# Banded and differential attention of a hybrid trunk: two loops made one, with a banded unit that holds a head of each key group

## The chip, the cores and the metric

The kernel runs on one core of one Trainium2 chip. The metric is the device time of one execution in microseconds (us). Of the kernel before there are three timed executions, 5348.61, 5355.44 and 5381.36 us, with a median of 5355.44 us, and one further execution under the profiler, from which every row below comes.

## The reference, cut to what matters

Two layers of one trunk run over 640 tokens: 128 context tokens (tile t = 0) and 512 latent tokens (tiles t = 1 to 4, 128 tokens each). Each layer projects its normalised input to queries, keys and values of three parallel head groups, mixes, projects back, and ends in a large channel mixer with 16,384 single-neuron experts. Two of the head groups matter here.

```
banded (B): 8 query heads, 2 key groups of 4 heads each, width 64
  context tile: s = q k^T / 8 over the tile's own 128 keys
  latent tile:  s over the cached 128 keys and the tiles t-1, t, t+1, masked to |i-j| <= 128
  p = softmax([s, sink_h]) without its last column ; out = p v
differential (C): 4 heads, each with two maps of width 32
  s_c = q_c k_c^T / sqrt(32) over 128 keys (context tile) or 512 + 128 keys (latent tiles)
  a = softmax(s_1) - lam * softmax(s_2) ; out = a v
```

A row's maximum is taken off before the exponential in both. A third group, an mLSTM matrix memory (A), follows in the program; its output and those of B and C lie side by side in one tile for the output projection.

## The kernel before, in words

The program is written engine by engine: each engine has its own list of instructions and runs it strictly in the order in which it is written, and semaphores tie the lists together. Nothing is scheduled by a planner, so the order of the calls in the Python text is the order on the chip. TensorE (PE) writes into eight PSUM banks, four that VectorE (DVE) empties (`vbank`, a ring of four) and four that ScalarE (ACT) empties (`sbank`, a ring of four). A writer opens a bank by waiting until the reader has emptied what was written into it four fills earlier, and the reader takes the banks in the order in which they were filled.

In each layer, after the projection and the rotary step, the attention runs as two stages with a barrier of PE, DVE and ACT between them and one behind.

- The **banded stage** has 20 units (t, g, pp), that is tile, key group and pair of heads. Line numbers are those of the profile. For a unit PE computes the scores of two heads of one key group (`scores`, L574: L581 for the context tile; L584 against the cached keys and L585 against the band for a latent tile). Both heads read the same 64 partitions. DVE adds the mask and copies (L920), appends the sink (L1050), takes the row maximum by an own instruction (L1052) and negates it (L1054); ACT takes the exponential with a row sum (L1585); PE transposes the weights block by block (`turn`, L596); ACT copies them out (L1595); PE multiplies with the values (`mixed`, L613); DVE takes the reciprocal (L1060) and scales into the output (L920). In the tiles 1 and 4 a unit has three blocks of 128 keys (cache and two tiles), in 2 and 3 four, in the context tile one. PE's order in an iteration is turn(u), mixed(u-1), scores(u+2).
- The **differential stage** has 20 units (t, h), tile and head. PE computes the two maps' scores (`c_score`, L631: L642 for the context tile, L647 with 512 keys and L651 with 128 for a latent tile; the two maps lie on different groups of 32 partitions); DVE copies them (L1088), takes the maximum (L1090), negates it (L1092); ACT takes the exponentials (L1608); DVE (`c_mid`, L1100 to L1105) takes the reciprocals and combines both maps; PE transposes (`c_turn`, L661); ACT copies (L1619); PE multiplies with the values (`c_mixed`, L676); DVE copies the output (L1111). DVE's order in an iteration is c_mid(u+1), c_finish(u-1), c_prep(u+2).

fp32 matmuls go through the engine as two instructions each, so a count of two rows in the profile is one call; a transpose is one instruction. The stage behind (A) is separated by a barrier of its own.

Of the kernel before, what the change touches and what calls it, by code (L numbers as in the profile page):

```python
# [159 lines left out]
def b_units():  # L160

    return [(t, g, pp) for t in range(NT) for g in range(2) for pp in range(2)]
# [31 lines left out]
def hybrid_step(nc, io):  # L194
    with ExitStack() as ctx:
# [88 lines left out]
        c_s = HT[:, H0:H0 + 2560].rearrange("p (s i n) -> p s i n", s=2, i=2)  # L284
        c_at = HT[:, H0 + 2560:H0 + 2560 + 1280].rearrange("p (s n) -> p s n", s=2)
# [152 lines left out]
        def _(pe):  # L438
# [66 lines left out]
            for layer in range(DEPTH):  # L505
# [68 lines left out]
                def scores(u):  # L574
                    t, g, pp = units[u]
                    r = slice(64 * g, 64 * g + 64)
                    for i in range(2):
                        ps = V.open(pe)
                        q = QKT[r, 2 * pp + i, t * P:(t + 1) * P]
                        if t == 0:  # L580
                            ins = pe.matmul(ps[:, 0:P], q, QKT[r, 4, 0:P], start=True, stop=True)  # L581
                        else:
                            loc = b_local(t)
                            pe.matmul(ps[:, 0:P], q, kcb[r, :], start=True, stop=True)  # L584
                            ins = pe.matmul(ps[:, P:P + P * len(loc)], q, QKT[r, 4, loc[0] * P:(loc[-1] + 1) * P],  # L585
                                            start=True, stop=True)
                        V.close(ins)
# [12 lines left out]
                def mixed(u):  # L600
                    t, g, pp = units[u]
                    nb = b_keys(t) // P
                    pe.wait_ge(sca_drained, turned[u])
                    ps = V.open(pe)
                    for i in range(2):
                        for b in range(nb):
                            if t == 0:
                                v = PR[:, 0, BV + 64 * g:BV + 64 * g + 64]
                            elif b == 0:
                                v = vcb[:, 64 * g:64 * g + 64]  # L610
                            else:
                                v = PR[:, b_local(t)[b - 1], BV + 64 * g:BV + 64 * g + 64]
# [12 lines left out]
                mixed(len(units) - 1)  # L625
                barrier()

# [52 lines left out]
                c_score(0)  # L680
                c_score(1)
                for u in range(len(cu)):
                    c_turn(u)
                    if u >= 1:
                        c_mixed(u - 1)
                    if u + 2 < len(cu):
                        c_score(u + 2)
                c_mixed(len(cu) - 1)
# [213 lines left out]
        def _(v):  # L902
# [41 lines left out]
            for layer in range(DEPTH):  # L944
# [93 lines left out]
                def prep(u):  # L1038
                    t, g, pp = units[u]
                    nk = b_keys(t)  # L1040
                    s = b_s[:, u % 2]
                    h = 4 * g + 2 * pp
# [7 lines left out]
                    v.tensor_scalar(s[:, :, nk:nk + 1], ROWS[:, R_SINK + h:R_SINK + h + 2].unsqueeze(2), 8.0, None, ALU.mult)  # L1050
                    v.drain()
                    v.tensor_reduce(bmax[:, u % 4, :], s[:, :, 0:nk + 1], AX_X, ALU.max)  # L1052
                    v.drain()
                    v.tensor_scalar(bmax[:, u % 4, :], bmax[:, u % 4, :], -0.125, None, ALU.mult).then_inc(b_scores, 1)  # L1054

                def finish(u):
                    t, g, pp = units[u]
                    h = 4 * g + 2 * pp
# [4 lines left out]
                    V.give(tt(MIX[:, t, MB + 64 * h:MB + 64 * h + 128].rearrange("p (i c) -> p i c", i=2),  # L1063
                              ps[:, 0:128].rearrange("p (i c) -> p i c", i=2),
                              brec[:, u % 4, :].unsqueeze(2).broadcast_to([P, 2, 64]), ALU.mult))

                prep(0)
                prep(1)
                for u in range(len(units)):
                    if u >= 1:  # L1070
                        finish(u - 1)
                    if u + 2 < len(units):
                        prep(u + 2)
                finish(len(units) - 1)
                barrier()

# [36 lines left out]
                c_prep(0)  # L1113
                c_prep(1)
                c_mid(0)
                for u in range(len(cu)):
                    if u + 1 < len(cu):
                        c_mid(u + 1)
                    if u >= 1:
                        c_finish(u - 1)  # L1120
                    if u + 2 < len(cu):
                        c_prep(u + 2)
                c_finish(len(cu) - 1)
# [368 lines left out]
        def _(a):  # L1492
# [49 lines left out]
            for layer in range(DEPTH):  # L1542
# [46 lines left out]
                exps(0)  # L1589
                exps(1)  # L1590
                for u in range(len(units)):
                    nk = b_keys(units[u][0])
                    for i in range(2):
                        ps = S.take(a)
                        S.give(a.activation(b_et[:, u % 2, i, 0:nk], ps[:, 0:nk], ACT.Copy))  # L1595
                    if u + 2 < len(units):
                        exps(u + 2)
                barrier()


# [11 lines left out]
                c_exp(0)  # L1612
                c_exp(1)
                for u in range(len(cu)):
                    nk = c_keys(cu[u][0])
# [159 lines left out]
        def _(sp):  # L1775
# [15 lines left out]
            for layer in range(DEPTH):  # L1791
                ph = 5 * layer
# [41 lines left out]
                sp.wait_ge(phase_done, 3 * (ph + 4))  # L1834
# [14 lines left out]
                sp.wait_ge(phase_done, 3 * (ph + 5))  # L1849
# [129 lines left out]
```

## Time and profile before

| what | value |
|---|---|
| median of three executions | 5355.44 us (5348.61 to 5381.36) |
| the profiled execution | 5313.35 us, of which the span of its core is 5311.5 us |
| busy share of PE, DVE, ACT in the span | 94 %, 56 %, 30 % |
| banded and differential stage, layer 0 | from 335.6 to 568.3 us of the span |
| banded and differential stage, layer 1 | from 2974.2 to 3214.4 us of the span |

The two stages are under a tenth of the span; the rest is mostly the channel mixer, in which PE is busy throughout. "Busy" of a pipelined engine says that instructions are in flight, not that it runs at its peak. PEclk is the granted share of TensorE's clock: 1.00 is its level of 2.4 GHz and 0.50 its level of 1.2 GHz; a mean between them is a mixture in time. The chain of waits is the chain of work that ended last, followed back from the end: what stands in it is what the time waited for.

### The profile page before, as it was taken

The page shows a single profiled execution, that of the slowest core. Times are in us where ns is not written, and L with a number is a line of the kernel's source. Part 1 is how long each engine was busy: PE and PEld are TensorE (multiplying, and loading weights), DVE is VectorE, ACT ScalarE, POOL GpSimd, SP SyncE. Part 2 cuts the span into 40 slices and gives each one's busy share as a digit, 9 for nine tenths or more (in the row PEclk, how much of TensorE's full clock was granted, in tenths as well). Part 3 has the DMA queues.
Part 4 walks back from the last instruction along what each step waited for, and adds up shares of the span by engine and source line. Part 5 has one row for each costly group of instructions (what it writes and reads, how often), then busy time and mean ns, then how long its engine had stood idle before and what let it go on. Part 6 is the DMA issues. An engine that isn't in the chain of part 4 may idle for free.

```text
span 5311.5 us, 71254 instructions
## 1 busy us (share of the span) xinstructions
PE 4981.1 (94%) x27494; PEld 4327.9 (81%) x27494; DVE 2961.6 (56%) x6964; ACT 1604.0 (30%) x2520; POOL 1219.8 (23%) x772
## 2 busy tenths in 40 slices
PE   8968879999999999999999787899999999999998
PEld 2956638999999998888739565499999999888887
DVE  1366731895555427777623667328955554277776
ACT  1123222333444422222211232223334444222222
POOL 0000000333222247422100000003332222474221
PEclk9966589999999999999999565899999999999999
DMA  6100021333444369888651000113334444698886
GB/s 259 57 8 1 2 91 40 120 122 114 162 159 160 149 213 309 300 295 293 218 221 61 5 1 26 67 51 120 121 114 160 160 160 161 214 309 298 297 295 208
DMA packets 275008, 812.57 MB, mean 153 GB/s; under 512 B 32008, under 2 KB 100104, under 8 KB 265224
## 3 DMA queue, kind: packets, MB, share of 16 engines
q1 hardware_dynamic: 190604, 525.10, 28.5%
q0 software_dynamic: 45056, 134.38, 7.4%
q10 hardware_dynamic: 39168, 151.01, 7.3%
q8 instruction: 73, 1.20, 0.1%
q14 instruction: 107, 0.88, 0.1%
HBM read 650.47 MB, written 159.91 MB: 153 GB/s over the span
## 4 chain that ended last, share of the span: by engine, by line
PE 87%; DVE 6%; ACT 2%; DVEq 2%; issue 1%; DMA 1%; SPq 0%; POOL 0%; ACTq 0%
PE sbank L487 11%; PE sbank L489 11%; PE sbank L488 11%; PE sbank L874 4%; PE sbank L877 4%; PE sbank L880 4%; PE vbank L874 4%; PE vbank L877 4%; PE vbank L880 4%; PE sbank L855 4%; PE vbank L513 3%; PE vbank L776 3%; DVE AR L920 2%; PE vbank L553 2%; PE vbank L552 2%; PE vbank L554 1%
## 5 line engine op out<-in xcount | busy, mean ns | idle before, releaser
L1758 POOL TENSOR_TENSOR UL<-AR,UH 128x1024 fp32r<-128x1024 f32 x256 | 626.5, 2448 | 3274.5 <-ACT UH L1525 3274.5
L487 PE MATMUL sbank<-HTH,UH 128*128 128x320 f32 x4096 | 1273.2, 311 | 15.1 <-POOL UL L1758 15.1
L488 PE MATMUL sbank<-HTL,UH 128*128 128x320 f32 x4096 | 1267.4, 309 | 0.0
L489 PE MATMUL sbank<-HTH,UL 128*128 128x320 f32 x4096 | 1267.1, 309 | 0.0
L487 PEld LDWEIGHTS sbank<-HTH,UH 128*128 128x128 f32 x4096 | 770.6, 188 | 15.5 <-issue 15.5
L488 PEld LDWEIGHTS sbank<-HTL,UH 128*128 128x128 f32 x4096 | 770.6, 188 | 0.0
L489 PEld LDWEIGHTS sbank<-HTH,UL 128*128 128x128 f32 x4096 | 770.3, 188 | 0.0
L1428 DVE TENSOR_SCALAR AR<-CON,AR 128x128 f32<-128x128 f32 x1024 | 320.7, 313 | 569.4 <-PE sbank L855 569.1
L1535 ACT ACTIVATE AR<-sbank 128x320 f32<-128x320 f32 x512 | 224.3, 438 | 1161.5 <-PE sbank L489 1161.4
L1721 ACT ACTIVATE VH<-AR 128x1024 fp32r<-128x1024 f32 x256 | 271.1, 1060 | 962.1 <-PE vbank L880 961.3
L1752 POOL DMA_INDIRECT AR<-in_v,AR x256 | 343.4, 1342 | 666.6 <-DVE AR L1321 627.3
L920 DVE TENSOR_TENSOR AR<-AR 128x512 f32<-128x512 f32 (+6 forms) x486 | 362.1, 754 | 230.7 <-DMA AR<-hidden 188.8
L1429 DVE TENSOR_SCALAR AR<-CON,AR 128x128 f32<-128x128 f32 x1024 | 457.6, 447 | 0.0
L920 DVE TENSOR_TENSOR HWL<-AR,HWH 128x512 fp32r<-128x512 f32 x256 | 177.2, 692 | 345.5 <-ACT HWH L1728 344.4
L1321 DVE SCALAR_TENSOR_TENSOR AR<-AR 128x1024 f32<-128x1024 f32 x254 | 326.2, 1284 | 27.5 <-DMA AR<-in_v,AR 4.3
L920 DVE TENSOR_TENSOR VL<-AR,VH 128x1024 fp32r<-128x1024 f32 x256 | 311.9, 1218 | 32.4 <-ACT VH L1721 32.4
L874 PE MATMUL sbank<-VH,HWH 128*128 128x512 f32 x1024 | 317.2, 391 | 9.4 <-DVE HWL L920 9.4
L877 PE MATMUL sbank<-VL,HWH 128*128 128x512 f32 x1024 | 317.0, 391 | 0.0
L880 PE MATMUL sbank<-VH,HWL 128*128 128x512 f32 x1024 | 316.5, 390 | 0.0
L877 PE MATMUL vbank<-VL,HWH 128*128 128x512 f32 x1024 | 315.3, 389 | 0.0
L874 PE MATMUL vbank<-VH,HWH 128*128 128x512 f32 x1024 | 315.2, 389 | 0.0
L880 PE MATMUL vbank<-VH,HWL 128*128 128x512 f32 x1024 | 315.2, 389 | 0.0
(223 smaller groups left out, 7613.9 us busy)
## 6 DMA issues: line engine op xcount, KB each, us to landing
AR<-in_u SPq DMA_DIRECT2D x256, 512.0 KB, 3.2
AR<-in_v SPq DMA_DIRECT2D x256, 512.0 KB, 4.6
hidden<-AR ACTq DMA_DIRECT2D x256, 320.0 KB, 2.2
gates<-AR ACTq DMA_DIRECT2D x16, 4096.0 KB, 12.4
AR<-gates SPq DMA_DIRECT2D x64, 1024.0 KB, 8.4
AR<-hidden SPq DMA_DIRECT2D x256, 256.0 KB, 8.6
AR<-in_w_ada SPq DMA_DIRECT2D x24, 2048.0 KB, 8.6
AR<-in_w_in SPq DMA_DIRECT2D x14, 1472.0 KB, 6.2
```

Of the source, the lines that this page charges most:

```text
L487: pe.matmul(ps, UH[:, b, k, :], HTH[:, k, cols], start=(k == 0), stop=False)
L488: pe.matmul(ps, UH[:, b, k, :], HTL[:, k, cols], start=False, stop=False)
L489: ins = pe.matmul(ps, UL[:, b, k, :], HTH[:, k, cols], start=False, stop=(k == KD - 1))
L874: pe.matmul(banks[2 * t + ch][:, :], HWH[:, b, rows], VH[:, b, ch * 512:(ch + 1) * 512], start=first, stop=False)
L877: pe.matmul(banks[2 * t + ch][:, :], HWH[:, b, rows], VL[:, b, ch * 512:(ch + 1) * 512], start=False, stop=False)
L880: ins = pe.matmul(banks[2 * t + ch][:, :], HWL[:, b, rows], VH[:, b, ch * 512:(ch + 1) * 512], start=False, stop=last)
L920: return v.tensor_tensor(out, a, b, op)
L1321: ins = v.scalar_tensor_tensor(ACC, VG[n % NV], hw0[:, n:n + 1], ACC, ALU.mult, ALU.add)
L1428: v.tensor_scalar(OH[:, k % 4, q, 1, :], iota, IGT[1][:, tok:tok + 1], None, ALU.is_equal)
L1429: ins = v.tensor_scalar(OH[:, k % 4, q, 0, :], iota, IGT[0][:, tok:tok + 1], IGT[2][:, tok:tok + 1], ALU.is_equal, ALU.mult)
L1752: g.indirect_dma_start(VG[n % NV], None, v_rows, bass.IndirectOffsetOnAxis(ap=eidx[:, n:n + 1], axis=0))\
L1758: g.tensor_tensor(UL[:, b % 2, :, :], UR[b % 2], UH[:, b % 2, :, :].bitcast(F32), ALU.subtract)\
```

## The change

The two loops become one loop over 20 pairs of a banded and a differential unit, on PE, DVE and ACT alike, and the barrier between them goes (the counts of barriers that SP waits for follow). PE's order in an iteration becomes turn(u), scores(u+2), c_turn(u), c_score(u+2), mixed(u-1), c_mixed(u-1); DVE's becomes prep(u+2), c_mid(u+1), c_prep(u+2), finish(u-1), c_finish(u-1).

A banded unit is now (t, j): head j of key group 0 and head j of key group 1, so that its two score matrices lie on different halves of the partitions. `scores` opens both banks first and issues the matmuls alternating between the halves. The row maxima stay as they are. The scratch of the differential stage moves, since both stages now hold theirs at once: its scores go to columns of the projection tile that are no longer read, its transposed weights to the work area.

```diff
 def b_units():
-    return [(t, g, pp) for t in range(NT) for g in range(2) for pp in range(2)]
+    return [(t, j) for t in range(NT) for j in range(4)]
...
+        c_s = PR[:, 1:NT, BQ:BQ + 640].rearrange("p (s i) n -> p s i n", s=2)
+        c_at = work(0, 1280).rearrange("p (s n) -> p s n", s=2)
...
                 def scores(u):
-                    t, g, pp = units[u]
-                    r = slice(64 * g, 64 * g + 64)
-                    for i in range(2):
-                        ps = V.open(pe)
-                        q = QKT[r, 2 * pp + i, t * P:(t + 1) * P]
...
+                    t, j = units[u]
+                    ps = [V.open(pe)]
+                    V.filled.n += 1
+                    ps.append(V.open(pe))
+                    V.filled.n -= 1
+                    half = [slice(64 * g, 64 * g + 64) for g in range(2)]
+                    q = [QKT[r, j, t * P:(t + 1) * P] for r in half]
...
+                        for g, r in enumerate(half):
+                            pe.matmul(ps[g][:, 0:P], q[g], kcb[r, :], start=True, stop=True)
+                        for g, r in enumerate(half):
+                            V.close(pe.matmul(ps[g][:, P:P + P * len(loc)], q[g],
+                                              QKT[r, 4, loc[0] * P:(loc[-1] + 1) * P], start=True, stop=True))
...
-                scores(0)
-                scores(1)
-                for u in range(len(units)):
-                    turn(u)
-                    if u >= 1:
-                        mixed(u - 1)
-                    if u + 2 < len(units):
-                        scores(u + 2)
-                mixed(len(units) - 1)
-                barrier()
...
+                for u in range(2):
+                    scores(u)
+                    c_score(u)
+                for u in range(len(units)):
+                    turn(u)
+                    if u + 2 < len(units):
+                        scores(u + 2)
                     c_turn(u)
-                    if u >= 1:
-                        c_mixed(u - 1)
                     if u + 2 < len(cu):
                         c_score(u + 2)
+                    if u >= 1:
+                        mixed(u - 1)
+                        c_mixed(u - 1)
...
                 for u in range(len(cu)):
+                    if u + 2 < len(cu):
+                        prep(u + 2)
                     if u + 1 < len(cu):
                         c_mid(u + 1)
-                    if u >= 1:
-                        c_finish(u - 1)
                     if u + 2 < len(cu):
                         c_prep(u + 2)
+                    if u >= 1:
+                        finish(u - 1)
+                        c_finish(u - 1)
```

On PE, in the latent tiles, a banded iteration before reads as follows (units with four blocks: scores of two heads one after the other, the transposes, then the values of the unit before):

```order
L584 MATMUL vbank<-AR 128x128
L585 MATMUL vbank<-AR 128x384
L584 MATMUL vbank<-AR 128x128
L585 MATMUL vbank<-AR 128x384
L596 MATMUL sbank<-CON,AR 128x128 x8
L613 MATMUL vbank<-AR 128x64 x8
```

Now one iteration of PE holds both kinds of unit. L652, L638, L642 and L667 are the differential transposes, scores and values, L616 the banded values, L599 the banded transposes, L587 and L589 the banded scores:

```order
L652 MATMUL sbank<-CON,AR 128x128 x5
L638 MATMUL vbank<-AR 128x512 x2
L642 MATMUL vbank<-AR 128x128 x2
L616 MATMUL vbank<-AR 128x64 x8
L667 MATMUL vbank<-AR 128x64 x5
L599 MATMUL sbank<-CON,AR 128x128 x8
L587 MATMUL vbank<-AR 128x128 x2
L589 MATMUL vbank<-AR 128x384 x2
```

The values of both kinds and the banded transposes now stand between the differential scores and the next banded scores.

On DVE the differential loop before read as follows (L1090 and L1092 are a unit's maximum, L1100 to L1105 the combination of the unit behind it, L1111 an output, L1088 the copies of the next scores):

```order
L1090 TENSOR_REDUCE SM<-AR 128x2
L1092 TENSOR_SCALAR SM<-SM 128x2
L1100 RECIPROCAL SM<-SM 128x2
L920 TENSOR_TENSOR SM<-SM 128x1
L1103 TENSOR_SCALAR AR<-AR,SM 128x640
L1105 SCALAR_TENSOR_TENSOR AR<-AR,SM 128x640
L1111 COPY AR<-vbank 128x64
L1088 COPY AR<-vbank 128x512 x2
```

Now an iteration of DVE begins with the mask of the banded scores (L917 with CON), the sink and the banded maximum (L1046 to L1050), then come the differential combination (L1084 to L1089), the copies and the maximum (L1072 to L1076); the two outputs (L1055 with L917, L1095) follow:

```order
L917 TENSOR_TENSOR AR<-vbank,CON 128x512 x2
L1046 TENSOR_SCALAR AR<-AR 128x2
L1048 TENSOR_REDUCE SM<-AR 128x2
L1050 TENSOR_SCALAR SM<-SM 128x2
L1084 RECIPROCAL SM<-SM 128x2
L917 TENSOR_TENSOR SM<-SM 128x1
L1087 TENSOR_SCALAR AR<-AR,SM 128x640
L1089 SCALAR_TENSOR_TENSOR AR<-AR,SM 128x640
L1072 COPY AR<-vbank 128x512 x2
L1072 COPY AR<-vbank 128x128 x2
L1074 TENSOR_REDUCE SM<-AR 128x2
L1076 TENSOR_SCALAR SM<-SM 128x2
```

Before, the combination followed directly on the maximum of the unit ahead; now two outputs and the whole banded preparation stand between.

## Rows read from the trace of the kernel before

**Rows 1.** The page: span, and TensorE's granted clock in 40 equal slices.
```profile
span 5311.5 us, 71254 instructions
PEclk9966589999999999999999565899999999999999
```
**Rows 2.** Busy time by stretch, both stages of each layer: PE, PEld, DVE, ACT, POOL, PEclk, DMA.
```profile
335.60:568.30 232.70, 206.31 (x900) 161.05 (x900) 142.39 (x352) 83.61 (x236) 0.00 (x0) 0.60 0.00 1
2974.20:3214.40 240.20, 213.45 (x900) 166.62 (x900) 142.32 (x352) 83.60 (x236) 0.00 (x0) 0.59 0.00 1
```
**Rows 3.** Chain of waits, layer 0: start us, us, engine, what, line, instructions merged.
```profile
344.65 0.72 PE vbank L584 x2
...
363.59 1.48 PE sbank L596 x6
...
378.86 1.90 PE sbank L596 x8
380.76 2.46 PE vbank L613 x12
383.22 0.72 PE vbank L584 x2
383.94 1.28 PE vbank L585 x2
385.22 0.43 PE vbank L584 x2
...
397.99 1.02 PE sbank L596 x8
399.01 1.73 PE vbank L613 x16
...
402.03 0.65 PE vbank L585 x2
...
435.62 0.58 PE vbank L642 x8
...
563.79 4.17 PE vbank L676 x20
```
**Rows 4.** Timeline of PE in the differential stage: start us, us, engine, line, shapes.
```profile
455.44 1.33 PE L661 MATMUL sbank<-CON,AR 128*128 128x128 f32 x5
...
457.01 2.08 PE L647 MATMUL vbank<-AR 32*128 32x512 f32 x4
458.88 0.63 PE L651 MATMUL vbank<-AR 32*128 32x128 f32 x2
```
**Rows 5.** Timeline of DVE in the differential stage; in brackets idle time before and releaser.
```profile
459.88 0.17 DVE L1100 RECIPROCAL SM<-SM 128x2 f32<-128x2 f32 x1 [1.80 <-ACT AR L1608]
...
461.62 0.22 DVE L1111 COPY AR<-vbank 128x64 f32<-128x64 f32 x1
461.75 0.68 DVE L1088 COPY AR<-vbank 128x512 f32<-128x512 f32 x1
```
**Rows 6.** Timeline of DVE in the banded stage, a unit with four blocks.
```profile
402.71 0.69 DVE L920 TENSOR_TENSOR AR<-vbank,CON 128x512 f32<-128x512 f32 x1 [0.18 <-PE vbank L585]
403.32 0.16 DVE L1050 TENSOR_SCALAR AR<-AR 128x2 f32<-128x2 f32 x1
...
404.93 0.16 DVE L1060 RECIPROCAL SM<-SM 128x2 f32<-128x2 f32 x1
```
**Rows 7.** Busy time by stretch around the changes of the clock, columns as in rows 2.
```profile
360.00:385.00 25.00, 25.00 (x88) 19.71 (x88) 9.38 (x22) 7.66 (x21) 0.00 (x0) 0.50 0.00 0
390.00:425.00 35.00, 35.00 (x244) 29.21 (x245) 22.59 (x52) 18.55 (x48) 0.00 (x0) 0.99 0.00 1
435.00:440.00 5.00, 1.03 (x11) 0.54 (x10) 3.43 (x16) 1.76 (x8) 0.00 (x0) 0.82 0.00 2
470.00:560.00 90.00, 81.17 (x291) 60.92 (x290) 62.89 (x137) 29.70 (x75) 0.00 (x0) 0.50 0.00 1
```
**Rows 8.** Timeline of PE in the stage behind, four calls on alternating halves.
```profile
598.41 1.23 PE L712 MATMUL vbank<-AR 64*128 64x128 f32 x8
```

More of the change, by code:

```diff
@@ L574, in scores @@
                 def scores(u):
[L575 to L587 removed]
+                    t, j = units[u]
[5 more added lines that the diff above has]
+                    q = [QKT[r, j, t * P:(t + 1) * P] for r in half]
+                    if t == 0:
+                        for g, r in enumerate(half):
+                            V.close(pe.matmul(ps[g][:, 0:P], q[g], QKT[r, 4, 0:P], start=True, stop=True))
+                    else:
+                        loc = b_local(t)
+                        for g, r in enumerate(half):
+                            pe.matmul(ps[g][:, 0:P], q[g], kcb[r, :], start=True, stop=True)
+                        for g, r in enumerate(half):
+                            V.close(pe.matmul(ps[g][:, P:P + P * len(loc)], q[g],
+                                              QKT[r, 4, loc[0] * P:(loc[-1] + 1) * P], start=True, stop=True))
                 turned = {}
@@ L600, in mixed @@
                 def mixed(u):
-                    t, g, pp = units[u]
+                    t, j = units[u]
                     nb = b_keys(t) // P
@@ L678, in c_mixed @@
                     V.close(ins)
-                c_score(0)
-                c_score(1)
-                for u in range(len(cu)):
+                for u in range(2):
[5 more added lines that the diff above has]
+                        scores(u + 2)
                     c_turn(u)
-                    if u >= 1:
-                        c_mixed(u - 1)
                     if u + 2 < len(cu):
                         c_score(u + 2)
+                    if u >= 1:
+                        mixed(u - 1)
+                        c_mixed(u - 1)
+                mixed(len(units) - 1)
                 c_mixed(len(cu) - 1)
@@ L1056, in finish @@
                 def finish(u):
-                    t, g, pp = units[u]
-                    h = 4 * g + 2 * pp
+                    t, j = units[u]
                     be_t.next(v)
@@ L1062, in finish @@
                     ps = V.take(v)
-                    V.give(tt(MIX[:, t, MB + 64 * h:MB + 64 * h + 128].rearrange("p (i c) -> p i c", i=2),
+                    V.give(tt(MIX[:, t, MB:MB + 512].rearrange("p (i h c) -> p i h c", i=2, h=4)[:, :, j, :],
                               ps[:, 0:128].rearrange("p (i c) -> p i c", i=2),
                               brec[:, u % 4, :].unsqueeze(2).broadcast_to([P, 2, 64]), ALU.mult))
-                prep(0)
-                prep(1)
-                for u in range(len(units)):
-                    if u >= 1:
[L1071 to L1075, printed above, removed]
                 cu = c_units()
@@ L1587, in exps @@
                     ins.then_inc(b_exps, 1)
[L1589 to L1598, printed above, removed]
                 cu = c_units()
@@ L1610, in c_exp @@
                     ins.then_inc(c_exps, 1)
-                c_exp(0)
-                c_exp(1)
+                for u in range(2):
+                    exps(u)
+                    c_exp(u)
                 for u in range(len(cu)):
+                    nk = b_keys(units[u][0])
+                    for i in range(2):
+                        ps = S.take(a)
+                        S.give(a.activation(b_et[:, u % 2, i, 0:nk], ps[:, 0:nk], ACT.Copy))
+                    if u + 2 < len(cu):
+                        exps(u + 2)
                     nk = c_keys(cu[u][0])
@@ L1791, in _ @@
             for layer in range(DEPTH):
-                ph = 5 * layer
+                ph = 4 * layer
                 if layer:
```

24 lines of the change are left out of this document (11 added, 13 removed).

## The prediction

> **What bounds the kernel now.** The page first: TensorE's clock is granted in full nearly everywhere, and the slices in which it is not lie at the attention of either layer [rows 1]. So the two attention stages are looked at by themselves. Together they take 232.7 us in layer 0 and 240.2 in layer 1, 472.9 us, at a mean grant of 0.60 and 0.59 [rows 2]; only there does the change put anything else on an engine. In neither does an engine's work fill the time by its count: DVE is busy 142 us, ACT 84.
>
> The chain of waits tells the two stages apart. In the banded stage nearly every piece is PE [rows 3]: transposes, values, scores, back to back. In the differential stage, which begins at 435.62, the chain alternates: DVE copies, takes the maximum, ACT does two exponentials, and only then DVE's reciprocal starts, after 1.80 us of idling [rows 5]. So there neither engine hides the other.
>
> The clock is the second thing to see. Over 360 to 385 us PE was busy for 25.00 of 25.00 us at a grant of 0.50, which is the 1.2 GHz level; after the units had gone from three to four key blocks, with PE as busy as before, it ran at 2.4 GHz from about 390 on, and it fell back in 435 to 440, when PE worked 1.03 us in 5; through the differential stage it stayed at 1.2 with PE busy 81 of 90 us [rows 7]. The same eight transposes took 1.90 us at the one level and 1.02 at the other [rows 3].
>
> **The change, part by part.** In the steady state one cycle is a serial loop between PE and DVE, which no engine's sum shows. DVE's second differential copy and what follows it release the banks; `mixed` needs the bank that the first differential copy empties. So: first copy done; PE does mixed, c_mixed, turn and the next scores; DVE, which is soon through with maximum and outputs, waits for these scores, masks them, takes their maximum, does c_mid, and copies the next differential scores. PE's c_turn and c_score lie beside DVE's part: 1.33 + 1.87 + 0.63 = 3.8 us at the low clock [rows 4] against 4.6 or more, so they cost nothing; if DVE's part became shorter than that they would.
>
> PE's part, four key blocks, at 1.2 GHz. Values, banded: 12 instructions took 2.46, so 16 take 3.28. Values, differential: 20 took 4.17, so 10 take 2.09. Eight transposes 1.90 [rows 3]. Scores: today 0.72 + 1.28 + 0.43 + 1.28 = 3.71 for two heads one after the other [rows 3]. On different halves they overlap: eight L712 instructions, four calls of 128 columns, took 1.23 us [rows 8], where one call alone takes 0.43 [rows 3]; and the two differential calls of 512 columns start 1.87 us before the next group [rows 4], while one alone would take an estimated 1.28 x 512/384 = 1.71. I take a pair as 1.10 of one call: 0.29 for the first call's extra (0.72 - 0.43), 0.43, and 1.41, so 2.13. Sum 9.40.
>
> DVE's part: an add every 0.61 us, two of them, then 1.61 from the sink to the point where the next instruction starts [rows 6], so 2.83; c_mid from 459.88 to 461.62, 1.74; the first copy 0.68 [rows 5]; 5.25. For hand-overs I take 0.3. **Cycle at 1.2 GHz: 14.95 us.** At 2.4 GHz: values 1.73 and, by count, 1.08, transposes 1.02, scores 0.15 + 0.22 + 0.65 x 1.10 = 1.08 [rows 3], together 4.91; **cycle 10.46 us.**
>
> Three blocks (tiles 1 and 4): 2.46 + 2.09 + 1.48 + 1.66 (scores of 0.29, 0.43 and two thirds of 1.41) = 7.69 at 1.2 GHz and, the same way, 4.00 at 2.4; DVE's part shrinks with the elements to an estimated 4.65; cycles 12.64 and 8.95. The context tile's four pairs: the banded ones took from 335.60 to 344.65, 9.05 us [rows 2, 3], I take as much for the differential ones, 18 in all, and set the new loop's fill and tail against what pairing saves there.
>
> A layer is then 8 x 14.95 + 8 x 12.64 + 18 = 239 us if the clock stays low, and 8 x 10.46 + 8 x 8.95 + 18 = 173 if it is high throughout, against a mean of 236.5 now. The whole effect hangs on the clock; at 1.2 GHz the serial loop eats both the pairing and the overlap.
>
> Which value? A cycle holds a dense run of PE (turn, scores, c_turn, much like the work before the rise near 390) and a thin one: c_score with 32 of 128 partitions, then a wait for DVE of about 1.7 us at the low clock and 3.5 at the high one (5.55 less c_turn and c_score at either level), much like 435 to 440, where it fell. I expect it to rise behind the dense run and fall behind the thin one, cycle after cycle. The risen part then lies mostly on c_turn and c_score, which are hidden, and little of it on the loop: I take one fifth of PE's part in the loop at 2.4 GHz. Cycles 14.05 and 11.9, layer 8 x 14.05 + 8 x 11.9 + 18 = 226 us, both 452: 21 us less than 473.
>
> The Trainium skill weighs in here: TensorE: Matmul & The Clock Gate, section "Why this matters for your kernels", asks for matmul work kept up without longer gaps and promises the full clock for it. The 25 us without a gap at 0.50 [rows 7] speak against that promise for this mix of small fp32 calls and transposes; the fall in 435 to 440 agrees with its other half, that gaps lose the clock. Taken at its word it would favour the high clock, which is the first rival below.
>
> The removed barrier costs or saves what the fill and tail say (PE's idle of about half a microsecond at 435); the moved scratch changes no size and no count, so nothing; the sink's two strided elements nothing, as DVE waits just ahead of them. ACT's 84 us per layer lie inside 226.
>
> **The rivals.**
> - The clock stays at 2.4 GHz through most of the loop. For: the banded stage kept it once it had it [rows 7], and PE has two kinds of work to fill with. Against: the thin run in each cycle. 173 us per layer, 127 less in all: about 5229 us. 0.20, spread from -60 to -127.
> - The clock never rises. For: it did not through 360 to 385 us of full work in the banded stage, nor in 470 to 560 in the differential one [rows 7]. 239 per layer, 5 more: 5360. 0.15.
> - DVE becomes the bound, PE's order notwithstanding: its 142 us of busy time per layer [rows 2] and an estimated 10 for the gaps between short instructions give 152 per layer, 168 less in all: 5187. Against it is that scores stand behind mixed and c_mixed on PE. 0.05.
> - The pairs do not overlap and the time gets longer. Place: `scores`, if the two halves run one after the other as now, 3.71 instead of 2.13, and 2.85 instead of 1.66 with three blocks, a price of 8 x 1.58 + 8 x 1.19 = 22 us per layer on a loop that then also stays at 1.2 GHz, as the banded stage did with such scores: 261 per layer, 49 more, 5404. It decides against the change as soon as a pair costs more than about 0.8 us over one call and the clock is low. Against: rows 8. 0.10.
>
> **How the numbers follow.** The profiled execution took 5313.35 us, 1.85 outside its span; the median of the runs is 5355.44, 42 us more, and I put the differences on the median. Forecast 5355 - 21 = **5334 us**, with 0.50 for the forecast, its own range 5310 to 5355 by a share at 2.4 GHz between nothing and two fifths of the loop. The range 5245 to 5395 leaves out DVE as the bound, the upper end of the high clock and half of the last rival. One per cent, 54 us, is about what a measurement here can tell from no change (the three runs span 33 us). Faster by over that: the first rival and the DVE bound, and a little of the forecast, 0.27; slower: half of the last rival, 0.06; within: 0.67.
>
> **What would show it.** In the changed profile the stage should last about 226 us per layer, with a mean grant near 0.65 that jumps between the levels, and repeat every 13 to 15 us in tiles 2 and 3. DVE should wait twice in a cycle, for the differential values (L667) and for the banded scores (L589), some 4 to 5 us together; PE should wait for the differential copy (L1072). A pair of L589 should take about 1.4 us at the low clock. It is wrong if the grant is near 1.00, if DVE hardly waits, or if a pair of L589 takes 2.5 us.

## The result, and the profile after

| | before | after |
|---|---|---|
| median of the first comparison (4 executions each) | 5368.40 us (5348.61 to 5381.46) | 5296.64 us (5288.33 to 5302.57) |
| median of a second one (29 and 12 executions) | 5342.11 us (5301.71 to 5384.19) | 5296.54 us (5286.44 to 5305.16) |
| the profiled execution | 5313.35 us | 5302.57 us |
| both attention stages in it, layer 0 and 1 | 232.7 + 240.2 = 472.9 us | 227.4 + 231.9 = 459.3 us |

The ratio of the times is 0.9868, 95% interval 0.9827 to 0.991, in the first comparison and 0.9939 (0.9907 to 0.997) in the second. The ratios leave out the executions of the kernel before that lie more than 1.5 per cent above its fastest, so the second one shows less gain than its two medians (45.6 us, 0.85%). The change is faster, by about one per cent; 5296.6 us lies in the range of the prediction, 37 us under its number. What needs an explanation is a contradiction: between the two profiled executions there are 11 us, between the medians 46 to 72.

The page of the kernel after, its span and TensorE's granted clock in 40 slices, beside [rows 1]:

```profile
span 5300.7 us, 71282 instructions
PEclk8966689999999999999999565999999999999999
```

The low digits still lie at the attention of either layer, where one 5 has become a 6 and one 8 a 9 (the first slice, a 9 and now an 8, lies ahead of it). Busy time of the two stages, against [rows 2], with its columns:

```profile
334.60:562.00 227.40, 185.38 (x900) 147.83 (x900) 139.62 (x352) 86.62 (x236) 0.00 (x0) 0.62 0.00 1
2967.80:3199.70 231.90, 183.03 (x900) 149.39 (x900) 139.52 (x352) 86.84 (x236) 0.00 (x0) 0.64 0.00 1
```

PE is busy for 21 to 30 us less per layer, DVE for about 3 us less and ACT for 3 us more, and the mean grant is 0.62 and 0.64. The chain of waits over one cycle with four key blocks, and the start of the next two (start us, us, what):

```profile
428.01 0.73 PE vbank L587 x4
428.74 1.33 PE vbank L589 x4
430.07 0.67 DVE AR L917
...
431.49 1.22 DVE SM L1048
...
434.68 0.61 DVEq L1073
...
435.43 3.64 PE vbank L616 x16
439.07 2.13 PE vbank L667 x10
441.21 1.71 PE sbank L599 x8
442.91 0.73 PE vbank L587 x4
...
457.65 0.66 PE vbank L587 x4
458.31 0.70 PE vbank L589 x4
...
464.37 3.13 PE vbank L616 x16
...
471.34 0.64 PE vbank L587 x4
```

The chain goes round between two engines: scores on PE (2.06 us), then DVE with mask, maximum, c_mid and the first differential copy (5.36 until PE starts again), then PE with both values and the transposes (7.48). This cycle lasts from 428.01 to 442.91, 14.90 us; the third one from 457.65 to 471.34, 13.69, because its scores took 1.36 instead of 2.06 and the banded values 3.13 instead of 3.64.

The timeline of DVE in that third cycle (in brackets the idle time before an instruction, and its releaser):

```profile
458.99 1.29 DVE L917 TENSOR_TENSOR AR<-vbank,CON 128x512 f32<-128x512 f32 x2 [2.79 <-PE vbank L589]
...
467.54 0.29 DVE L917 TENSOR_TENSOR AR<-vbank,SM 128x128 f32<-128x128 f32 x1 [0.43 <-PE vbank L616]
469.67 0.23 DVE L1095 COPY AR<-vbank 128x64 f32<-128x64 f32 x1 [1.84 <-PE vbank L667]
```

DVE stands still for 2.79 + 0.43 + 1.84 = 5.06 of 13.69 us, for the scores and for the values. The timeline of PE in the same cycle:

```profile
458.15 0.81 PE L589 MATMUL vbank<-AR 64*128 64x384 f32 x4
...
460.55 0.39 PE L642 MATMUL vbank<-AR 32*128 32x128 f32 x4
464.37 3.13 PE L616 MATMUL vbank<-AR 128*128 128x64 f32 x16 [3.44 <-DVE AR L1072]
```

PE in turn is idle for 3.44 us while DVE works, behind c_score, until the differential copy (L1072). The clock in this cycle, busy time by stretch:

```profile
454.00:457.50 3.50, 3.50 (x18) 3.25 (x17) 0.37 (x2) 1.20 (x3) 0.00 (x0) 0.50 0.02 5
457.50:461.00 3.50, 3.44 (x22) 2.15 (x21) 1.93 (x4) 0.60 (x1) 0.00 (x0) 0.91 0.00 0
461.00:464.40 3.40, 0.03 (x1) 0.06 (x1) 3.17 (x8) 2.17 (x6) 0.00 (x0) 1.00 0.00 0
464.40:466.00 1.60, 1.60 (x10) 1.60 (x11) 1.51 (x4) 0.00 (x0) 0.00 (x0) 0.67 0.00 0
466.00:471.00 5.00, 5.00 (x26) 4.94 (x25) 1.55 (x5) 2.21 (x5) 0.00 (x0) 0.50 0.00 0
```

Most of the full clock falls where it gains nothing for the cycle: it rises behind the dense run of values and transposes, covers c_turn and c_score, which lie beside DVE's work, and 3.4 us of idling, and falls again once the values have begun. Only the scores ahead of c_turn and the first of the values gain by it. In the whole stage of layer 0 these waits add up so (line, engine, shapes, count | busy us, mean ns | idle us before, releaser):

```profile
L616 PE MATMUL vbank<-AR 128*128 128x64 f32 x235 | 49.8, 395 | 39.5 <-DVE AR L1072 39.5
...
L1095 DVE COPY AR<-vbank 128x64 f32<-128x64 f32 x19 | 4.2, 222 | 25.6 <-PE vbank L667 25.6
...
L917 DVE TENSOR_TENSOR AR<-vbank,CON 128x512 f32<-128x512 f32 x16 | 10.3, 686 | 24.7 <-PE vbank L589 24.7
```

In this layer PE waits 39.5 us for DVE at one place, DVE 50.3 us for PE at two.

### The profile page after: what moved, and what is told of

Read it like the earlier page. It is cut to its first block, busy times and chain, and to the rows that moved or that the text cites. A ratio compares the mean times of both kernels' runs of the same rounds, so it can differ in the third digit from the quotient of the medians.

```text
span 5300.7 us, 71282 instructions
## 1 busy us (share of the span) xinstructions
PE 4934.0 (93%) x27494; PEld 4300.9 (81%) x27494; DVE 2956.4 (56%) x6964; ACT 1610.1 (30%) x2520; POOL 1216.7 (23%) x772
## 4 chain that ended last, share of the span: by engine, by line
PE 89%; DVE 6%; DVEq 3%; ACT 1%; issue 1%; DMA 1%; SPq 0%; POOL 0%; ACTq 0%
PE sbank L488 11%; PE sbank L486 11%; PE sbank L487 11%; PE sbank L871 4%; PE sbank L874 4%; PE sbank L877 4%; PE vbank L871 4%; PE vbank L877 4%; PE vbank L874 4%; PE sbank L852 4%; PE vbank L512 3%; PE vbank L773 3%; DVE AR L917 2%; PE vbank L616 2%; PE vbank L552 2%; PE vbank L551 2%
## 5 line engine op out<-in xcount | busy, mean ns | idle before, releaser
L917 DVE TENSOR_TENSOR AR<-AR 128x512 f32<-128x512 f32 (+6 forms) x486 | 362.1, 755 | 231.3 <-DMA AR<-hidden 189.7
L917 DVE TENSOR_TENSOR HWL<-AR,HWH 128x512 fp32r<-128x512 f32 x256 | 177.2, 692 | 348.0 <-ACT HWH L1712 347.0
L917 DVE TENSOR_TENSOR VL<-AR,VH 128x1024 fp32r<-128x1024 f32 x256 | 311.9, 1218 | 31.4 <-ACT VH L1705 31.4
```

Of the source, the lines that this page charges most:

```text
L917: return v.tensor_tensor(out, a, b, op)
```

## The experiments

Two theories were to be told apart at first. The one: the new loop is the serial loop of the prediction, pairing pays, and the clock sets the rest. The other: the gain between the medians comes from something else than the trace of these stages shows. Times are medians of the executions taken, ratios stand against the kernel before.

**The kernel before again (e1), unchanged.**

> The kernel before, unchanged, run again for its clock. In its profile the banded stage got TensorE's 2.4 GHz after 54 us in layer 0 and 70 us in layer 1, and lasted 99.8 and 107.4 us; its timed executions were 35 to 68 us longer than that profiled one. Theory (the banded stage sits at the edge of the clock): in some executions the clock does not rise there at all; the stage then lasts 10 + 8 x 6.8 + 8 x 8.9 = 136 us per layer, which makes 5313 + 36 + 28 = about 5377 us with both layers low and 5341 to 5349 with one; spans and mean granted clocks go together, about 0.007 of the mean clock for each 36 us. Rival (the timed runs are longer for another reason, outside the attention): spans differ by tens of us at the same mean clock, and the profile shows a banded stage of 100 to 107 us again.

Measured: 5346.08 us, but from 5297.36 to 5383.84; ratio 0.9983 (0.9935 to 1.0031). The kernel before has no one time. Over 78 of its executions the time runs from 5297 to 5385 us (median 5342), and the mean granted clock of the core from 0.926 down to 0.909 with it: 5297.36 us at 0.926, 5346.25 at 0.916, 5383.84 at 0.909, so 0.007 of the clock for each 36 us, as the theory had it. All executions of the kernel after lie within 19 us. So the profiled execution of before, 5313.35 us, is one of the quick ones, and where the others lose their time was the next thing to find.

**Three more looks at the kernel before (e10, e11, e12), unchanged.**

> The kernel before, unchanged, for one more profiled execution. Theory: executions of this kernel differ by the moment at which the clock rises in the banded stage and by nothing else. Then the differential stage is 134 us per layer whatever the total, as in the other two profiled executions, and the two banded stages together are 207 us (as there, at 5312 us) plus what the execution is longer than 5312; at 5345 they would be about 240 us at a mean grant near 0.6. Rival: the differential stage or the rest of the program varies; then the banded stages stay at 207 us whatever the total.

> The same as the run before it, again for one more execution of the kernel before: theory, the two banded stages together are 207 us plus what the execution is longer than 5312 us, the two differential stages 134 us each; rival, the banded stages stay at 207 us and the difference lies elsewhere.

> The same once more: theory, the two banded stages together are 207 us plus what the execution is longer than 5312 us, the two differential stages 134 us each; rival, the banded stages stay at 207 us and the difference lies elsewhere.

Measured: 5338.23, 5355.54 and 5312.24 us. The banded stage of either layer, columns as in [rows 2], first in the profiled execution that the prediction rests on:

```profile
335.60:435.40 99.80, 97.08 (x504) 79.99 (x504) 53.18 (x140) 41.18 (x120) 0.00 (x0) 0.73 0.00 1
2974.20:3081.60 107.40, 104.21 (x504) 85.55 (x504) 53.14 (x140) 41.18 (x120) 0.00 (x0) 0.68 0.00 1
```

In e10 (in e1 its two lasted 96.1 and 112.1 us):

```profile
334.50:430.60 96.10, 93.23 (x504) 77.10 (x504) 53.34 (x140) 41.15 (x120) 0.00 (x0) 0.76 0.00 1
2966.50:3103.40 136.90, 135.35 (x504) 111.88 (x504) 53.28 (x140) 41.36 (x120) 0.00 (x0) 0.50 0.00 1
```

And in e11, with 30 us out of the middle of its second one:

```profile
334.50:446.60 112.10, 108.81 (x504) 89.09 (x504) 53.28 (x140) 41.14 (x120) 0.00 (x0) 0.65 0.00 1
2983.90:3120.80 136.90, 135.35 (x504) 111.88 (x504) 53.29 (x140) 41.36 (x120) 0.00 (x0) 0.50 0.00 1
...
3045.00:3075.00 30.00, 30.00 (x114) 24.58 (x112) 11.08 (x24) 9.22 (x23) 0.00 (x0) 0.50 0.00 1
```

The same 504 instructions take 96, 100, 107, 112 or 137 us, with the busy time of DVE and ACT the same within 0.2 us; what differs is the grant and with it PE's busy time. At 136.9 us the clock did not rise at all, though PE was busy without a gap (30.00 of 30 us). The two banded stages together take 207.2, 208.2, 233.0, 249.0 and, in e12, 203.4 us; span less this sum is 5104.3, 5101.8, 5103.4, 5104.7 and 5107.0. So the rest of the program, the differential stage with it (132.3 to 132.9 us in before, e10, e11 and e12), is the same within about 5 us, and the whole spread lies in the banded stage. The two ends fit as well: two stages of 96.0 would give 5104 + 192 + 2 = 5298 us (the lowest seen is 5297), two of 136.9 give 5380 (twelve executions lie at 5379 to 5385). The theory stands, the rival is out.

When the clock rises, it does so at the same kind of place. In the profiled execution of before, layer 0 (two pieces of PE's timeline, then busy time by stretch):

```profile
386.86 1.97 PE L596 MATMUL sbank<-CON,AR 128*128 128x128 f32 x8
388.62 2.75 PE L613 MATMUL vbank<-AR 128*128 128x64 f32 x16
```

```profile
385.00:390.30 5.30, 5.30 (x22) 4.20 (x20) 2.91 (x6) 0.99 (x3) 0.00 (x0) 0.50 0.01 3
390.30:435.00 44.70, 43.45 (x313) 36.95 (x312) 27.47 (x67) 23.13 (x60) 0.00 (x0) 1.00 0.00 1
```

Five executions of this kernel were profiled, with ten banded stages. In eight the clock rises, each time while PE does a unit's values (L613) behind eight transposes (L596), never in the scores: 46.6 to 46.7 us after the start of the stage in three (they last 96 us), 54.7 in one (100), 71.5 and 71.7 in two (107), 80.9 and 81.0 in two (112). In the other two it goes through the same pieces and stays at 0.50 (137). So the few lengths of the stage are the few units in which the rise can fall.

The median execution, 5342 us, thus has 5342 - 2 - 5104 = 236 us of banded stages and some 501 us of both, where the profile shown had 473.

**Pairing alone (e2): the two loops and the barrier of before, with the paired units of the change, and its scores, mixed, prep and finish for them.**

```diff
-    return [(t, g, pp) for t in range(NT) for g in range(2) for pp in range(2)]
+    return [(t, j) for t in range(NT) for j in range(4)]
...
```

> Only the pairing: a banded unit has a head of each key group and its scores alternate between the halves, but the two stages stay apart with their barrier. Theory (in the change the pairing gains and the serial loop of the interleaving gives part of it back): transposes, values and paired scores follow each other densely, the clock rises within the first four-block units or before them, the banded stage lasts 80 to 90 us per layer, the differential stage 132.7 as before; a layer 213 to 223 us, so 4 to 14 us less per layer than the change: 5265 to 5290 us. Rival (the interleaving is what gains, by hiding ScalarE's exponentials): a pair saves 1.6 us of 8.9 in a stage that stays at 1.2 GHz, 117 us, a layer 250, and the time 5320 to 5345, slower than the change.

Measured: 5261.72 us (5259.05 to 5295.87), ratio 0.9854 (0.9795 to 0.9913), 3 us under the range of the theory and far from the rival. Layer 0, banded and then differential stage:

```profile
336.30:412.50 76.20, 67.15 (x504) 54.48 (x504) 51.51 (x140) 41.15 (x120) 0.00 (x0) 0.91 0.00 1
412.50:545.20 132.70, 109.25 (x396) 81.09 (x396) 89.08 (x213) 42.40 (x116) 0.00 (x0) 0.51 0.00 1
```

With paired scores the banded stage gets the full clock for most of its time in both layers (76.2 and 75.6 us, 0.91 and 0.92; 80 to 90 us had been expected), where the old one gets it late or never. The differential stage is as it was. A layer takes 208.9 and 208.3 us, 21 less than with the change: **interleaving, in this order, gives back 35 us of what pairing alone is worth.** One execution of six, 5295.87 us at a clock of 0.884, stays unexplained.

**Interleaving alone (e3): the loop of the change with the old units, and scores, mixed, prep and finish as before.**

```diff
-    return [(t, j) for t in range(NT) for j in range(4)]
+    return [(t, g, pp) for t in range(NT) for g in range(2) for pp in range(2)]
...
```

> Only the interleaving: the one loop of the change in its order, with banded units of two heads of one key group as before. Theory (serial loop between TensorE and VectorE): the scores stand in the loop, a cycle grows by 3.71 - 2.13 = 1.6 us and the clock rises less, since the dense run is thinner; cycles of 15 to 16.5 us instead of 13.66, a layer 250 to 262 us instead of 230, the time 5340 to 5365. Rival (the interleaving carries the gain and the pairing adds little): cycles of 13.7 us, 5300 us.

Measured: 5334.56 us (5328.28 to 5343.01), ratio 1.0006 (0.9978 to 1.0034). The stage of layer 0, and the two heads' scores of one unit in the chain of waits:

```profile
334.40:577.60 243.20, 221.51 (x900) 170.68 (x900) 141.29 (x352) 86.58 (x236) 0.00 (x0) 0.55 0.00 1
```

```profile
432.42 0.72 PE vbank L583 x2
433.14 1.28 PE vbank L584 x2
434.42 0.43 PE vbank L583 x2
434.85 1.29 PE vbank L584 x2
```

One head after the other takes 3.72 us, paired it is 2.06, and a cycle with four blocks 16.0 us (432.42 to 448.43), as the theory had it; the layers, 243.2 and 246.5 us, and the time are a few us better than its ranges. The stages together take 489.7 us, 12 less than the median execution of before. So the two halves do not add up to the change: by the medians pairing alone is worth 80 us, interleaving alone 8 (by the ratio nothing), both 46. With paired scores the stage of e2 had a grant of 0.91; interleaved, the same paired units are in a loop with 0.62 and 0.64, part of which falls on idling.

**Filling PE's idle time (e4): the change, with three matmuls on constants ahead of `mixed` in 15 iterations per layer.** Their result is read by nobody.

```diff
                     if u + 2 < len(cu):
                         c_score(u + 2)
+                    if 4 <= u < len(cu) - 1:
+                        fill = S.open(pe)
+                        for _ in range(3):
+                            pe.matmul(fill[:, :], ident, CON[:, 0:512], start=True, stop=True)
```

> The change with three more matmuls of 128 x 512 on constants in each of 15 iterations, between the differential scores and the values, where TensorE waits for VectorE; their result is overwritten and read by nobody. Theory (the loop is slow because the clock falls in this thin run of every cycle): the clock stays at 2.4 GHz nearly throughout, a cycle falls from 13.66 to about 10.5 to 11 us although TensorE has 2.6 us of work more, a layer lasts about 180 us, the time is 5297 - 95 = about 5200. Rival (the clock follows something else, or the wait is not on the loop): the fillers take 3 x 1.71 = 5.1 us at 1.2 GHz of which the wait hides about 2, each of 15 cycles grows by about 3 us: 5297 + 2 x 45 = about 5387.

Measured: 5205.78 us (5201.88 to 5210.02), ratio 0.9737 (0.9682 to 0.9792). The stage of layer 0, then PE's idle time as the filler leaves it:

```profile
334.40:514.40 180.00, 166.12 (x990) 113.32 (x990) 139.29 (x352) 83.53 (x236) 0.00 (x0) 0.91 0.00 1
```

```profile
442.70 0.49 PE L587 MATMUL vbank<-AR 64*128 64x128 f32 x4
...
445.74 2.84 PE L684 MATMUL sbank<-CON 128*128 128x512 f32 x6
449.25 1.97 PE L616 MATMUL vbank<-AR 128*128 128x64 f32 x16 [0.67 <-DVE AR L1076]
453.15 0.49 PE L587 MATMUL vbank<-AR 64*128 64x128 f32 x4
```

With 2.84 us of needless work where PE had stood still 3.44 us, the clock stays up (0.91), and the cycle is 453.15 - 442.70 = 10.45 us. More work made the kernel 91 us faster. The edit does two things, it fills the idle run and it adds dense calls; the next experiment takes the idle run away and adds nothing.

**Another order (e5): the change, with each engine's order turned so that neither waits for the other's next piece.** PE does the values before the differential scores, DVE the outputs before c_mid and the next copies.

```diff
+                    if u >= 1:
+                        mixed(u - 1)
+                        c_mixed(u - 1)
                     if u + 2 < len(cu):
                         c_score(u + 2)
-                    if u >= 1:
-                        mixed(u - 1)
-                        c_mixed(u - 1)
...
                         prep(u + 2)
+                    if u >= 1:
+                        finish(u - 1)
+                        c_finish(u - 1)
                     if u + 1 < len(cu):
                         c_mid(u + 1)
                     if u + 2 < len(cu):
                         c_prep(u + 2)
-                    if u >= 1:
-                        finish(u - 1)
-                        c_finish(u - 1)
```

> The change with two pieces moved: TensorE does the values of both units before the differential scores, and VectorE writes both outputs before it combines the differential maps. Then the bank that the values need was emptied an iteration earlier, and neither engine waits for the other once per cycle. Theory (the change is held by that serial loop, and by the low clock which the wait in it brings): TensorE works without a gap, its clock stays mostly at 2.4 GHz, VectorE with 8.7 us per cycle is nearly the bound; cycles of 9 to 10.5 us, a layer 158 to 171 us instead of 230, the time about 5297 - 130 = 5170. Rival (the loop only changes its place: the outputs now wait for the values in front of the differential combination): cycles stay at 13 to 14 us, 5280 to 5300.

Measured: 5170.86 us (5164.06 to 5176.51), ratio 0.9697 (0.9648 to 0.9745). The stage of layer 0, and DVE's timeline from one maximum to the next:

```profile
335.50:499.60 164.10, 141.33 (x900) 110.79 (x900) 137.51 (x352) 83.04 (x236) 0.00 (x0) 0.80 0.00 1
```

```profile
420.07 1.22 DVE L1048 TENSOR_REDUCE SM<-AR 128x2 f32<-128x1026 f32 x1
...
427.16 1.28 DVE L917 TENSOR_TENSOR AR<-vbank,CON 128x512 f32<-128x512 f32 x2
428.59 1.22 DVE L1048 TENSOR_REDUCE SM<-AR 128x2 f32<-128x1026 f32 x1
```

The cycle is 428.59 - 420.07 = 8.52 us, and in it no DVE instruction shows idle time before it: in such a cycle DVE is the bound. It is not so at the end of the stage, where from 449.0 to 499.6 DVE is busy for 37.06 of 50.60 us. The mean grant rose from 0.62 to 0.80 with no work added, so with paired scores the idle run had cost the loop much of its clock. The same instructions, in another order, are worth 126 us more than the change gave.

**The same order without pairs (e6): e5 with the old units, and scores, mixed, prep and finish as before.**

```diff
-    return [(t, j) for t in range(NT) for j in range(4)]
+    return [(t, g, pp) for t in range(NT) for g in range(2) for pp in range(2)]
...
```

> The order of e5_order with the units of the kernel before (two heads of one key group, scores one after the other). Theory (without pairing TensorE's work is longer and thinner and its clock stays at 1.2 GHz; then TensorE itself is the bound): a cycle with four blocks is its sum, 3.28 + 2.09 + 1.90 + 3.71 + 1.3 + 2.5 = 14.8 us, a layer 228 to 237, the time about 5300. Rival (the order alone does it): cycles within 1.6 us of those of e5_order, 5190 to 5220.

Measured: 5313.58 us (5306.73 to 5317.45), ratio 0.9955 (0.9923 to 0.9986). The stage of layer 0:

```profile
336.00:572.70 236.70, 233.35 (x900) 182.97 (x900) 142.31 (x352) 83.72 (x236) 0.00 (x0) 0.51 0.00 1
```

PE is busy for 233 of 236.7 us and yet runs at 1.2 GHz nearly throughout (0.51); here PE is the bound. Against the kernel before, the loop in the better order is worth 29 us without pairing and 171 with it. This is the second case, beside the 136.9 us of e10 and e11, in which PE had no gaps to speak of and the clock did not rise.

**A filler in the kernel before (e7): five matmuls on constants, once per layer, in the fourth iteration of the banded loop.**

```diff
                     if u + 2 < len(units):
                         scores(u + 2)
+                    if u == 3:
+                        fill = S.open(pe)
+                        for _ in range(5):
+                            pe.matmul(fill[:, :], ident, CON[:, 0:512], start=True, stop=True)
```

> The kernel before with five matmuls of 128 x 512 on constants once per layer, in the banded stage behind the last context unit; their result is overwritten and read by nobody. Theory (the spread of the kernel before, 5301 to 5384 us, is the moment at which the clock rises in its banded stage, or that it does not): the fillers lift the clock there in every execution and the stage keeps it, so that it lasts about 90 us per layer instead of 96 to 138; about 5285 us with a spread under 15 us. Rival (the spread comes from elsewhere, or the clock falls again at once): median 5342 plus about 15 us of fillers, the spread of 80 us stays.

Measured: 5288.22 us (5284.56 to 5292.42, 12 executions), ratio 0.9915 (0.9887 to 0.9942). The banded stage of layer 0 (that of layer 1 lasted 90.0 us):

```profile
338.20:428.00 89.80, 86.44 (x518) 69.25 (x522) 53.26 (x140) 41.31 (x120) 0.00 (x0) 0.88 0.00 1
```

Ten calls in all take 54 us off the median, and the spread shrinks from 82 us in the same comparison to 8. The clock rises within the fillers, 20.5 and 19.5 us after the start of the stage, and then stays up for 64 us in either layer, to within 7 us of its end; what differs between executions of the kernel before is only when, or whether, that happens. These ten calls do more for the time than the whole change.

**The change again (e8), beside the same executions of before as e5 to e7.**

> The change, unchanged, on the chip and in the hour of the three others, for a fair distance to them and to many runs of the kernel before. Theory: 5288 to 5303 us again with cycles of 13.66 us, so 45 us under the median of 5342 that 23 runs of the kernel before gave, not the 72 us that its first four suggested. Rival: the distance is 72 us again.

Measured: 5296.54 us (5286.44 to 5305.16), ratio 0.9939 (0.9907 to 0.997), stages of 224.4 and 231.3 us. It repeats to 0.1 us. The 72 us came from the first four executions of the kernel before, whose median, 5368, lies 26 us above that of the 29 here.

**Order and filler together (e9): e5 with one matmul on constants per iteration behind c_score.**

```diff
                     if u + 2 < len(cu):
                         c_score(u + 2)
+                    if 4 <= u < len(cu) - 2:
+                        fill = S.open(pe)
+                        pe.matmul(fill[:, :], ident, CON[:, 0:512], start=True, stop=True)
```

> The order of e5_order with one more matmul of 128 x 512 on constants in each of 14 iterations behind the differential scores; its result is overwritten and read by nobody. Theory (what e5_order leaves, a grant of 0.80 and 164 us per layer, is still partly clock; with it at 2.4 GHz throughout, VectorE with 8.7 us per four-block cycle is the bound): cycles of 8.7 to 9.3 us, a layer 153 to 158, the time about 5155. Rival (VectorE was the bound already): the time of e5_order, 5171, or some us more for the fillers.

Measured: 5158.33 us (5153.99 to 5160.44), ratio 0.9673 (0.9632 to 0.9714); stages of 159.9 and 157.2 us at 0.87 and 0.86. It is the fastest version seen, 138 us under the change, and nearer to the theory's 5155 than to the rival's 5171; the layers lie at and just over the upper end of the theory's 153 to 158. In the order of e5 a higher clock of PE has little left to give: 12.5 us.

## Why the prediction was right, and where it was off

The forecast, a serial loop between PE and DVE at a clock that jumps within each cycle, is what the trace shows; the number came out 37 us too high, nearly all of it because of one term.

- **The cycle.** At the low clock I had 14.95 us; the one from 428.01 lasts 14.90. By parts: paired scores 2.13 forecast and 2.06 measured; DVE's part with the hand-over 5.25 + 0.3 and 5.36; banded values 3.28 and 3.64; differential values 2.09 and 2.13; transposes 1.90 and 1.71. At the high clock I had 10.46; the cycle of e4 lasts 10.45.
- **The clock.** I expected it to rise behind the dense run, fall behind the thin one, and to lie mostly on what is hidden, and took one fifth of PE's loop part at 2.4 GHz, for 14.05 us; the typical cycle is 13.69. The mean grant is 0.62 and 0.64 for a forecast near 0.65. That the idle run costs the clock was argued there; e4 and e5 show it: filled, or taken away by the order, the grant is 0.91 and 0.80.
- **The layer.** 226 us forecast, 227.4 and 231.9 measured, in e8 224.4 and 231.3. By parts it is in some measure luck: in layer 0 the eight cycles that begin with four-block scores take 112.4 us, as forecast (8 x 14.05), though singly they run from 13.62 to 14.90; of the eight with three-block scores, for which I had 11.9 each, the last four take 12.7 to 13.9 us and the first three 8.0 to 9.3, since the values in them are still those of the context tile, together 92.3 us for 95.2; start and end take 22.7 us for 18.
- **The waits.** DVE 5.06 us per cycle, for L589 and L667 as named, with a third wait of 0.43 us for L616 that I had not named; PE for L1072. A pair of L589 took 1.33 us at the low clock, for "about 1.4".
- **The step that was mis-sized** is "against a mean of 236.5 now", and with it "I put the differences on the median". The profiled execution was 42 us under the median of the runs shown, and I treated these 42 us as lying elsewhere in the program, which the change leaves alone. As far as the median over all executions is longer than the profiled one, the difference lies in the banded stage, which the change replaces. With 250 us per layer, half of the 501 us of the median execution, the same sum gives 2 x 226 - 501 = -49 and 5342 - 49 = 5293 us, for 5296.5 measured. (Of the 41 us between 5334 and 5293, 13 are the median of three executions against that of 78, and 28 the stage.) [rows 7] held the hint: a stage whose clock rises in its midst, after 25 us of full work at 0.50, has a time that hangs on the moment of the rise, and the mean grants of [rows 2] say nothing of how steady that moment is.
- **The rivals.** The clock staying high needed a filler (e4, 180 us per layer for 173 worked out). The clock never rising is out at 0.62; the pairs do overlap (2.06 us against 3.72 in e3). DVE as the bound was rightly put on PE's order: with that order turned (e5) it comes true, in the cycles with four blocks, and the layer lasts 164 us for 152 worked out: DVE is idle for 26.6 us of it where I had put 10, half of that at the end of the stage, where PE stands in the chain of waits as well.

By the prediction's own terms the narrower range, that of the forecast itself, runs from about 5307 us (two fifths of the loop at 2.4 GHz) to 5360 (none), not from 5310 to 5355. Both ends lie above the 5296.6 us measured, for the baseline stands in them too.

The measured gain, 1.3% by the ratio of the first comparison and 0.6% by that of the second, lies at the bound of one per cent between "within" and "faster".

**What stays open:** why the clock of the kernel before rises in one unit and not in another, or not at all, with the same instructions in the same order, and by what the paired scores bring the full clock. The runs show that it is so, and that ten dense calls settle it.

## What to carry to other kernels

When two stages are interleaved, follow one whole cycle through both engines' orders before counting busy time: an in-order engine that has to wait for the other's next piece makes a serial loop, and here the better order, on top of the interleaving and the pairing, was worth more (126 us) than those two together (46 us); without the pairing the same order gave little (29 us in all). Where a stage runs at a clock that rises in its midst, one profiled execution is no baseline; compare the times and granted clocks of several before taking a difference off the median. If a profile shows TensorE idle just where its clock is up, try a little needless work there.

## What the runs showed of the hardware

- PE busy with hardly a gap did not bring the full clock: 136.9 us of the banded stage with PE busy 135.35 stayed at 0.50 in e10 and e11, and 236.7 us with PE busy 233.35 at 0.51 in e6, with unpaired fp32 scores in both. With paired scores the banded stage of e2 had 0.91 while PE was busy for 67.15 of 76.20 us only.
- The same program's banded stage took 96, 100, 107, 112 or 137 us, from one execution to the next and from one layer to the other, by the unit in which the clock rose (before, e1, e10, e11, e12).
- Needless matmuls made the kernel faster: three calls per iteration by 91 us (e4), ten calls in the whole program by 54 us (e7).
- Two heads' fp32 scores on different halves of the partitions took 2.06 us at the low clock, one after the other on the same half 3.72 (after, e3).
